# Expert weights in units of 512 rows by 1024 columns, all six split, in a new order

**Profile.** The page is one execution under the profiler, slowest core; times in us unless marked ns, Lnnn a source line. Parts: engine busy times, 40 slices in busy tenths (PEclk is TensorE's granted clock), DMA queues, the critical chain, the costliest instruction groups (busy, mean ns, idle before and its releaser), DMA issues.

```text
span 1471.8 us, 17544 instructions
## 1 busy us (share of the span) xinstructions
PE 1404.0 (95%) x6207; PEld 928.3 (63%) x6207; DVE 1152.3 (78%) x1306; ACT 814.0 (55%) x749; POOL 157.8 (11%) x203
## 2 busy tenths in 40 slices
PE   6999993999999999999999999999999999999994
PEld 4887452666666666666666666666666666666662
DVE  5756145788888888888888888888888888888886
ACT  4133130656565556666666666666665665565554
POOL 2900003000000000000000000000000000000000
PEclk8899985999999999999999999999999999999997
DMA  8003732799999999999999999999999999999995
GB/s 258 1 1 121 280 118 75 278 359 357 358 357 356 359 363 361 356 356 357 356 357 358 356 357 355 358 356 356 356 358 355 357 357 359 357 358 356 357 356 181
DMA packets 219952, 455.69 MB, mean 310 GB/s; under 512 B 6061, under 2 KB 7754, under 8 KB 219930
## 3 DMA queue, kind: packets, MB, share of 16 engines
q1 hardware_dynamic: 208922, 423.19, 79.7%
q0 software_dynamic: 7520, 26.35, 7.4%
q10 hardware_dynamic: 3488, 5.85, 1.3%
HBM read 436.11 MB, written 19.27 MB: 309 GB/s over the span
## 4 chain that ended last, share of the span: by engine, by line
PE 93%; DMA 3%; DVE 2%; ACT 1%; issue 0%; SPq 0%; POOLq 0%; POOL 0%; DVEq 0%
PE bank L1203 20%; PE bank L1198 20%; PE bank L1197 20%; PE bank L1187 15%; PE bank L1102 4%; PE bank L976 3%; PE bank L1175 3%; PE bank L1003 3%; PE bank L996 2%; DMA ring<-in_w_in 1%; DMA wout<-in_w_out 1%; PE bank L1042 1%; DMA hx<-sums 0%; PE bank L1050 0%; PE bank L1041 0%
## 5 line engine op out<-in xcount | busy, mean ns | idle before, releaser
L781 DVE TENSOR_TENSOR ring_low<-ring,high_of 128x2048 fp32r<-128x2048 f32 x322 | 724.7, 2282 | 150.6 <-ACT high_of L570 150.5
L570 ACT ACTIVATE high_of<-ring 128x2048 fp32r<-128x2048 f32 x324 | 602.3, 1907 | 152.2 <-PE bank L1198 150.5
L1197 PE MATMUL bank<-high_of,x_split 128*96 128x512 f32 x1024 | 427.4, 417 | 0.0
L1198 PE MATMUL bank<-high_of,x_split 128*96 128x512 f32 x1024 | 403.9, 394 | 0.0
L1203 PE MATMUL bank<-ring_low,x_split 128*96 128x512 f32 x1024 | 279.5, 395 | 0.0
L1187 PE MATMUL bank<-ring,rows 128*96 128x512 f32 x512 | 225.0, 592 | 0.0
L1198 PEld LDWEIGHTS bank<-high_of,x_split 128*96 128x96 f32 x1024 | 166.2, 162 | 70.9
L1203 PEld LDWEIGHTS bank<-ring_low,x_split 128*96 128x96 f32 x1024 | 165.6, 162 | 71.0
L1197 PEld LDWEIGHTS bank<-high_of,x_split 128*96 128x96 f32 x1024 | 165.9, 162 | 69.6
L627 ACT ACTIVATE y_both<-bank,gate_c 96x512 f32<-96x512 f32 x64 | 43.9, 685 | 265.8 <-PE bank L1187 198.8
L1187 PEld LDWEIGHTS bank<-ring,rows 128*96 128x96 f32 x512 | 83.5, 163 | 120.9 <-issue 119.3
(11 more groups left out here) (196 smaller groups left out, 1215.6 us busy)
## 6 DMA issues: line engine op xcount, KB each, us to landing
ring<-in_w_gate SPq DMA_DIRECT2D x65, 2048.0 KB, 15.8
ring<-in_w_up SPq DMA_DIRECT2D x65, 2048.0 KB, 16.3
ring<-in_w_down SPq DMA_DIRECT2D x64, 2048.0 KB, 14.7
ring<-in_w_in SPq DMA_DIRECT2D x2, 2048.0 KB, 17.8
wout<-in_w_out SPq DMA_DIRECT2D x2, 2048.0 KB, 11.8
hx<-in_x SPq DMA_DIRECT2D x4, 512.0 KB, 3.9
sums<-hx ACTq DMA_DIRECT2D x1, 2048.0 KB, 8.4
normed_rows<-work ACTq DMA_DIRECT2D x1, 2048.0 KB, 12.0
```

Of the source, the lines that this page charges most:

```text
L570: s.activation(half_unit(high_of[buffer], p), half_unit(ring[u], p), ACT.Copy).then_inc(high_set, 1)
L781: v.tensor_tensor(half_unit(ring_low[u], p), half_unit(ring[u], p), half_unit(high_of[buffer], p), ALU.subtract).then_inc(low_set, 1)
L1197: mm(dst, high[:, k, :], wh[:, k, :], start=False, stop=False)
L1198: i = mm(dst, low[:, k, :], wh[:, k, :], start=False, stop=False)
```

**Starting point.**

- median of 3 runs: 1471.85 us
- profiled execution: span 1471.8 us
- TensorE busy: 1404.0 us, 95%
- VectorE busy: 1152.3 us, 78%
- ScalarE busy: 814.0 us, 55%
- DMA moved: 455.69 MB, mean 310 GB/s; 355 to 363 GB/s in the expert loop
- chain that ended last: PE 93%, DMA 3%, DVE 2%, ACT 1%

**Task.**

```python
def expert_block(args):
    toks, e = args
    xb = h_pad[toks]
    gate = jnp.minimum(xb @ w_gate[e] + b_gate[e], SWIGLU_LIMIT)
    up = jnp.clip(xb @ w_up[e] + b_up[e], -SWIGLU_LIMIT, SWIGLU_LIMIT)
    glu = gate * jax.nn.sigmoid(SWIGLU_ALPHA * gate)
    return ((up + 1.0) * glu) @ w_down[e] + b_down[e]
...
h = h + segment_sum(y * gate)      # then a last rms_norm
```

**Modification.** A unit is now 512 rows by 1024 columns, so one line of it in memory is 4 KB and not 2 KB, and all six units are split. Each matmul unit writes two banks. The gate of the next expert is computed between up and down of this one; the first gate is computed ahead of the loop, and the last expert computes one more gate, of which nothing is used. There are three `high_of` buffers. The rows are normed with the weight before they are stored, so x needs no multiplication when it is transposed, and x has two sets of split parts. The sigmoid with its product becomes one Gelu_apprx_sigmoid on ScalarE, with the cap put on its result. Both halves of y are scaled after the last down unit.

```diff
 # ScalarE, in the loop
-                        high_part(2, A, j % 2)
-                        sigmoid(0)
-                        high_part(3, A, (j + 1) % 2)
-                        high_part(4, A, j % 2)
-                        actT_out(0)
-                        sigmoid(1)
-                        high_part(0, A + 1, (j + 1) % 2)
-                        actT_out(1)
-                        for i, h in enumerate((1, 0)):
-                            act.wait_ge(down_ready, A * 2 + (i + 1))
...
-                        high_part(1, A + 1, j % 2)
+                        high_part(UP_0, T, A + 1, 0)
+
+                        act.wait_ge(unit_done, T)
+                        for h in range(2):
+                            s.activation(glu_t[:, h * COLS:(h + 1) * COLS], bank[h][0:CAP, :], ACT.Gelu_apprx_sigmoid
+                                         ).then_inc(glu_set, 1)
+                        x_high_out((r * (NE + 1) + b * UNROLL + (j + 1)) * 2, (j + 1) % 2)
+                        high_part(UP_1, T + 1, A + 1, 1)
+                        high_part(GATE_0, T + 2, G, 2)
+                        high_part(GATE_1, T + 3, G, 0)
+                        high_part(DOWN_0, T + 4, A + 1, 1)
+                        act_high_out(0)
+                        act_high_out(1)
+                        high_part(DOWN_1, T + 5, A + 1, 2)
+
+                        act.wait_ge(unit_done, T + 6)
+                        act.wait_ge(sums_landed, A * 16 + FIRST_SUMS - 16)
+                        for h in range(2):
                             s.activation(y_rows[j % 2][:, h * COLS:(h + 1) * COLS], bank[4 + h][0:CAP, :], ACT.Copy,
                                          scale=gate_c[0:CAP, j:j + 1]).then_inc(y_scaled, 1)
 # VectorE, in the loop
                         mark(b * UNROLL + (j + AHEAD))
-                        cap_gate(0)
-                        low_part(2, A, j % 2)
-                        activate(0)
-                        low_part(3, A, (j + 1) % 2)
+                        low_part(UP_0, T, 0)
+                        x_low_out((r * (NE + 1) + b * UNROLL + (j + 1)) * 2, (j + 1) % 2)
+                        low_part(UP_1, T + 1, 1)
...
-                        cap_gate(1)
-                        act_rest(0)
-                        low_part(4, A, j % 2, (0,))
+                        low_part(GATE_0, T + 2, 2)
+                        dve.wait_ge(unit_done, T + 2)
+                        activate(0)
                         activate(1)
-                        x_out((r * (NE + 1) + b * UNROLL + (j + 1)) * 2)
-                        low_part(4, A, j % 2, (1,))
-                        act_rest(1)
-                        low_part(0, A + 1, (j + 1) % 2)
-                        low_part(1, A + 1, j % 2)
+                        low_part(GATE_1, T + 3, 0)
+                        low_part(DOWN_0, T + 4, 1, (0,))
+                        act_low_out(0)
+                        act_low_out(1)
+                        low_part(DOWN_0, T + 4, 1, (1,))
+                        low_part(DOWN_1, T + 5, 2)
 # TensorE
+            def unit(u, S, buffer, parts, first_bank, pieces=(0, 1)):
+
+                high, low = parts
+                wh = high_of[buffer][:].rearrange("p (k n) -> p k n", k=KU)
+                wl = ring_low[ring_of[u]][:].rearrange("p (k n) -> p k n", k=KU)
+                k0 = (u % 2) * KU
+                for p in pieces:
+                    pe.wait_ge(high_set, S * 2 + (p + 1))
+                    for k in (2 * p, 2 * p + 1):
+                        for x in (high, low):
+                            for h in range(2):
+                                mm(bank[first_bank + h][0:CAP, :], x[:, k0 + k, :], wh[:, k, h * COLS:(h + 1) * COLS],
+                                       start=False, stop=False)
+
+                    pe.wait_ge(low_set, S * 2 + (p + 1))
+                    for k in (2 * p, 2 * p + 1):
+                        for h in range(2):
+                            i = mm(bank[first_bank + h][0:CAP, :], high[:, k0 + k, :], wl[:, k, h * COLS:(h + 1) * COLS],
+                                   start=False, stop=u % 2 == 1 and k == KU - 1)
...
+                    if p:
+                        i.then_inc(unit_done, 1)
...
+                        x_transpose(j + 1, r * per_round + b * 2 + (j + 1) // 2, I)
+                        bias(j % 2, 1, 2)
+                        unit(UP_0, T, 0, own, 2)
+                        pe.wait_ge(y_scaled, A * 2 + 2)
+                        find(I)
+                        unit(UP_1, T + 1, 1, own, 2)
+
+                        pe.wait_ge(glu_set, A * 2 + 2)
+                        pe.wait_ge(bias_set, X + 2)
+                        pe.wait_ge(xl_set, X * 2 + 4)
+                        bias((j + 1) % 2, 0, 0)
+                        unit(GATE_0, T + 2, 2, other, 0)
+                        unit(GATE_1, T + 3, 0, other, 0, (0,))
+                        act_transpose(0)
+                        act_transpose(1)
+                        unit(GATE_1, T + 3, 0, other, 0, (1,))
+
+                        pe.wait_ge(place_set, I + 1)
+                        bias(j % 2, 2, 4)
                         pe.wait_ge(act_low_set, A * 2 + 1)
...
+                        unit(DOWN_0, T + 4, 1, (act_high, act_low), 4)
                         pe.wait_ge(act_low_set, A * 2 + 2)
...
+                        unit(DOWN_1, T + 5, 2, (act_high, act_low), 4)
```

More of the change, by code:

```diff
@@ L25 @@
+import math
 from contextlib import ExitStack
@@ L57 @@
 LIMIT, ALPHA = 7.0, 1.702
+GLU_LIMIT = LIMIT / (1.0 + math.exp(-ALPHA * LIMIT))
 EPS = 1e-5
@@ L62 @@
 BODIES = NE // UNROLL
-SPLIT = 5
 UNITS = 6
+GATE_0, GATE_1, UP_0, UP_1, DOWN_0, DOWN_1 = range(UNITS)
+KU = KC // 2
 COLS = 512
+PER_ROUND = UNITS * NE + 2
+HIGHS = 3
 AHEAD = 2
@@ L92, in build @@
         for u in range(UNITS):
[L93 to L98, removed]
+            ring.append(lent(f"ring{u}", [P, KC * COLS]))
+            ring_low.append(sb(f"ring_low{u}", [P, KC * COLS], F32R))
+        hx = lent("hx", [P, NT, D])
+        wout_rows, high_of = [], [sb("high_of0", [P, KC * COLS], F32R)]
         for h in range(2):
             wout_rows.append(lent(f"wout{h}", [P, KC * COLS]))
-            high_of.append(sb(f"high_of{h}", [P, KC * COLS], F32R))
+            high_of.append(sb(f"high_of{h + 1}", [P, KC * COLS], F32R))
         slot = [r[:].rearrange("p (k n) -> p k n", k=KC) for r in ring]
@@ L160, in build, with split_parts @@
         x_rows = [rows_0[0:CAP, i * D:(i + 1) * D] for i in range(2)]
[L161 to L170, removed]
+        glu_t, act_t = (rows_0[0:CAP, i * D:(i + 1) * D] for i in range(2, 4))
+        def split_parts(t):
+            return [t[:, i * KC * CAP:(i + 1) * KC * CAP].rearrange("p (k n) -> p k n", k=KC) for i in range(2)]
+        x_parts = [split_parts(t) for t in x_splits]
+        act_high, act_low = split_parts(act_split)
+        g_ffn = third[0][:, 0:D]
         y_rows = [y_both[:, i * D:(i + 1) * D] for i in range(2)]
@@ L182, in build @@
         pace = sb("pace", [1, 2 * UNROLL + 1])
+        spare_act = sb("spare_act", [P, 1])
         zeros = sb("zeros", [CAP, D // 4])
@@ L264, in build @@
         gathered = [sem(f"gathered{i}") for i in range(2)]
[L265 to L271, removed]
+        x_T, xh_set, xl_set, bias_set = sem("x_T"), sem("xh_set"), sem("xl_set"), sem("bias_set")
+        high_set, low_set, high_used, unit_done = (
+            sem("high_set"), sem("low_set"), sem("high_used"), sem("unit_done"))
+        glu_set, up_capped, act_set = sem("glu_set"), sem("up_capped"), sem("act_set")
+        act_T, act_high_set, act_low_set = sem("act_T"), sem("act_high_set"), sem("act_low_set")
+        y_scaled = sem("y_scaled")
+        g_ffn_in, h_rows_set = sem("g_ffn_in"), sem("h_rows_set")
         bias_in, bias_step, parts_set = sem("bias_in"), sem("bias_step"), sem("parts_set")
@@ L282, in spread, with unit_tile, turn @@
             return ap.unsqueeze(2).to_broadcast([ap.shape[0], ap.shape[1], n])
-        weight = [a["w_gate"], a["w_up"], a["w_gate"], a["w_up"], a["w_down"], a["w_down"]]
-        which_half = [0, 0, 1, 1, 0, 1]
+        weight = [a["w_gate"], a["w_gate"], a["w_up"], a["w_up"], a["w_down"], a["w_down"]]
+        ring_of = [0, 4, 1, 2, 5, 3]
         def unit_src(at, u):
-            c = which_half[u] * COLS
+            k = (u % 2) * KU
             whole = weight[u][0].rearrange("e d n -> (e d n)")
-            return whole[bass.ds(at, D * D)].rearrange("(k p n) -> p k n", p=P, n=D)[:, :, c:c + COLS]
+            return whole[bass.ds(at, D * D)].rearrange("(k p n) -> p k n", p=P, n=D)[:, k:k + KU, :]
+        def unit_tile(u):
+            return ring[ring_of[u]][:].rearrange("p (k n) -> p k n", k=KU)
         def half_unit(ap, p):
             return ap[:, p * (KC // 2) * COLS:(p + 1) * (KC // 2) * COLS]
+        def turn(r, e, pos):
+            return r * PER_ROUND + e * UNITS + (2 + pos)
         block = ctx.enter_context(nc.Block())
```

(170 more changed lines are left out.)

63 lines of the change are left out of this document (17 added, 46 removed).

**Predicted.** TensorE was taken to set the pace in the expert loop. The sum was 1471.85 + 78 (longer experts) + 12 (extra gate units) + 8 (small losses) = 1570 us, range 1530 to 1597 us.

**Effect.** Change in run time: +17.3%.

The changed kernel takes 1727.13 us, median of 4 runs (1725.35 to 1729.68), against 1472.3 us before on the same chip (median of 4): ratio 1.1735, 95% interval 1.1718 to 1.1751. It is slower by 255 us. The forecast was slower, but 1570 us with a range of 1530 to 1597 us.

What follows compares the result with a forecast made beforehand.

Steps and rivals of the forecast that it cites:

- TensorE sets the pace before: In the expert loop before the change: the chain of waits stays on TensorE's matmuls, 37.45 us from expert to expert.
- its own work falls from 37.45 to 36.15 us an expert: Last down half: 6.87 us of fp32 matmuls become 24 split ones, 5.57 us; alone, 42 us less over 32 experts.
- a stand of about 2.1 us: Next first up unit: its high half starts only after both y scalings, so TensorE stands some 2.1 us an expert.
- a wait of 0.45 us for the low part: Next first up unit: VectorE's low half (2.24 us) outlasts TensorE's use of the high half (1.86 us), 0.45 us more.
- Stands of about 1 us at gate 1 and 0.2 us at down: Later in each expert: VectorE, started late with about 32 us of work left, makes TensorE stand there.
- "small losses": Over the whole run: waits, signals and a later end of y add some 8 us.
- Two gate units more per run: Last expert's unused next gate, once per run: 2 x 5.57 + 0.46 = 11.6 us more.
- the 39.9 forecast: Length of one expert in the loop: 36.15 + 3.75 = 39.9 us, +2.45, which is +78 us with 32 experts.

**Why the prediction was wrong.**

The change made the kernel slower by 255 us because in each of 31 experts TensorE stood twice and then, behind many of these stands, ran its matmuls at half the clock for a time. The larger part is the hand-over of the bias row by GpSimd, and the prediction did not have it. With the bias row copied ahead of the gather, alone, the kernel took 1562 us instead of 1727. With the high part of the next unit ahead of the scaling of y in three of four experts, alone, it took 1637 us. With both it took 1474.5 us, and the kernel before, run beside it, 1472.1 us.

- **TensorE sets the pace before, and its own work falls from 37.45 to 36.15 us an expert: right.** With both edits, the experts without a stand take 36.18 us from y to y, at a granted clock of 1.00.
- **The high part behind the scaling of y costs a stand of about 2.1 us and a wait of 0.45 us for the low part: right in mechanism and nearly in size.** The trace after lists, in an expert without the table load, a stand of 2.13 us, and in 16 of 31 experts a wait of about 0.24 us for a low part. With the bias row copied early, an expert with these two and no slow matmuls takes 39.26 us, 3.1 more than one without a stand. A table load of 1.28 us, once in four experts, lies on the same path and was not counted; it makes the stand 3.65 us. In the kernel with both edits the one expert in four that keeps this order and has the load takes 41.64 us, 5.5 more than its neighbours: the stand and slow matmuls behind it.
- **Stands of about 1 us at gate 1 and 0.2 us at down, since VectorE starts late: wrong.** TensorE waited for low parts for 3.8 us in the whole loop after, and with the bias stand taken away for 2.1 us. VectorE's late start is made up within the expert.
- **No term for GpSimd, and only 8 us of "small losses" for all other waits and signals: this is the step that failed.** The prediction followed ScalarE, VectorE and TensorE through the new order but left GpSimd out. The biases of the next gate are now needed in the middle of the expert, and GpSimd copies that bias row behind a gather, which waits for the places that VectorE writes. From the places to the row it takes 5.8 us; TensorE is there 2.4 to 4.3 us too soon, 3.75 us on average, 116 us in 31 experts. With the slow matmuls behind these stands that is 165 us, by the run with the row copied first.
- **GpSimd's durations of before were not those of after.** The three steps took 0.18, 0.95 and 0.28 us before and 2.17, 2.82 and 0.61 us after. Before, VectorE ran a step with one operand, from the banks, right behind the places (0.68 us); after, it subtracts low halves with both operands in on-chip memory (2.24 us each). With VectorE held back until the row is copied, and no order changed, the steps fell to 0.18, 0.95 and 0.27 us and the kernel took 1599 us. The Trainium skill, "SBUF — State Buffer", Who interferes with whom, states that a VectorE instruction "with two SBUF inputs contends with a GpSimd instruction that reads SBUF"; the runs agree, 2.17 us against 0.18 for the same one-element step. The run with VectorE held back does not tell operands in on-chip memory from other work of VectorE; that a step with its operand in the banks does no harm is read from the kernel before, where GpSimd's steps were short beside it.
- **The clock was not in the sum.** Behind a bias stand of 4.33 us the granted clock was 0.52 over seven microseconds, and the two bias matmuls and the twelve behind them took 6.00 us, where they take 3.21 us at the full clock with the row copied first. Over the loop after the granted clock was 0.94, where it was 1.00 before. Of the 9.3 us by which an expert after (45.5) is longer than one without a stand (36.18), 3.75 are the bias stand, 2.5 the stand at the high part with the table load in it and 0.1 the wait for low parts. What is left is 3.0 us. In an expert with the stand at the high part alone and the full clock 0.7 us was left in the same way (39.26 less 36.18, 2.14 and 0.26), so some 2.3 us an expert are the lower clock, an estimate, about 70 us in 31 experts.
- **Two gate units more per run, 11.6 us: in the code, but hidden in the total and not measured by themselves.** The first bias matmul comes at 240.97 us, where it came at 248.98, so the shorter way to the loop gives back 8 us of it.

That the weights come in lines of 4 KB is no cause of the loss: with both edits they arrive at 365 GB/s, and no wait for them is left in the loop.

The size was wrong, 255 us where 98 were forecast. Without the bias stand the expert takes 40.3 us, near the 39.9 forecast, and the kernel 1562 us against the 1570 forecast; part of that nearness is chance, since stands that did not come made up for the table load and the clock.

**What to carry to other kernels.**

When work is moved to an earlier place in a loop, follow every operand of it back to its producer, the small ones on the helper engine too: here the late copy of one small bias row cost 165 of the 255 us. Take a helper's durations from a stretch in which its neighbours do what they will do after the change. And when a stand is priced, price the slow matmuls behind it as well.

**What the runs showed of the hardware.**

- A one-element addition on GpSimd takes 0.18 us, and 2.17 us when VectorE begins a low half (2.24 us, two operands in on-chip memory) just before it. The issue of an indirect gather goes from 0.95 to 2.82 us beside the next low half, and the small bf16 copy from 0.27 to 0.61 us beside an element-wise step of VectorE of 0.69 us with two such operands. The addition and the copy ended about 0.1 us or less behind VectorE's instruction: at 763.90 us for a low half that ended at 763.86, and, with the bias row copied early, a copy that met a low half from its start took 2.29 us (to 778.79, the low half to 778.67).
- Adding a wait to VectorE made the kernel 128 us faster (1727 to 1599 us), because it freed GpSimd, which TensorE was waiting for.
- A stand of 2.13 us at the high part sometimes left TensorE at the full clock (eight matmuls in 2.07 us, an expert of 39.26 us) and sometimes brought it down for a while (eight in 3.20 us, 40.08 us for the same work); the stands of 3.65 and 4.33 us in the timelines shown were followed by slow matmuls. What decides it was not tried.
